# Order of the gathers, the splits and the row numbers around the first expert of a mixture-of-experts stage

## What was changed

The first gather takes the spare quarters ahead of the rows, with a semaphore of its own. TensorE transposes the quarters, does the w1 half of block 0's spare product, transposes the rows, and does the w3 half; six filling matmuls ahead of this go. ScalarE makes all of block 0's high parts before the block. VectorE makes pieces 2 to 4 of block 0 right after the gates' splits, and piece 1 earlier still. The slot factors of blocks 0 and 1 and block 2's one-hot move behind pieces 6 and 7 of block 0. The row numbers for the table, before ahead of block 0, are worked out in block 0 after x_lo of block 1 (first choice) and after block 1's pieces 0 to 3 (second choice). GpSimd issues block 2's gather ahead of the 16 scatters, no longer behind them.

```diff
-        sidg_bank = [[bank[:, 4 * c:4 * c + 4] for c in range(2)] for bank in (pz[1], po, pa_)]
+        sidg_bank = [[bank[:, at0 + 4 * c:at0 + 4 * c + 4] for c in range(2)] for bank, at0 in ((pz[1], 512), (pz[1], 520), (pa_, 0))]
...
@@ -611,17 +611,18 @@
             def first_gather(b):
                 pool.wait_ge(S["first_ok"], 2 * b + 2)
-                for buf, src, ids in ((xgAs[b % 2], x1_dram, firstA), (xgBs[b % 2], x1_quarters, firstB)):
-                    pool.indirect_dma_start(buf[:, :], None, src, bass.IndirectOffsetOnAxis(ids[:, b:b + 1], 0)).then_inc(S["xg_in"], 16)
+                for buf, src, ids, done in ((xgBs[b % 2], x1_quarters, firstB, "xg_in" if b else "xgB_in"), (xgAs[b % 2], x1_dram, firstA, "xg_in")):
+                    pool.indirect_dma_start(buf[:, :], None, src, bass.IndirectOffsetOnAxis(ids[:, b:b + 1], 0)).then_inc(S[done], 16)
             first_gather(0)
-            pool.wait_ge(S["xg_in"], 32)
+            pool.wait_ge(S["xg_in"], 16)
             first_gather(1)
+            pool.wait_ge(S["xgB_in"], 16)
+            pool.wait_ge(S["xtr_ps"], NXR)
+            pool.wait_ge(S["xg_in"], 48)
+            first_gather(2)
             scatter(0)
             scatter(1)
-            pool.wait_ge(S["xtr_ps"], NXR)
-            pool.wait_ge(S["xg_in"], 64)
-            first_gather(2)
...
@@ -659,7 +660,7 @@
                 pool.wait_ge(S["idxq_ok"], b + 1 - DIRECT if ready is None else ready)
                 pool.wait_ge(S["xtr_ps"], NXR * (b - buf))
-                pool.wait_ge(S["xg_in"], 32 * b)
+                pool.wait_ge(S["xg_in"], 32 * b - 16)
...
@@ -1071,22 +1072,24 @@
             spin(8)
             for b in range(2):
                 slot_gates(b)
-            spin(6)
...
-                pe.wait_ge(S["xg_in"], 32 * b + 32)
+                if first_block(b) and rounds == (2,):
+                    pe.wait_ge(S["xgB_in"], 16)
+                else:
+                    pe.wait_ge(S["xg_in"], 32 * b + 16)
...
             def pe_block(b, nxt, buf=0, nbuf=0):
-                pe.wait_ge(S["xTh_ok"], NXR * b + (1 if first_block(b) else NXR))
-                spare_gu(b)
+                if first_block(b):
+                    pe.wait_ge(S["xTh_ok"], 1)
+                    spare_gu(b, 0)
+                    x_transposes(b, (0, 1), buf)
+                    spare_gu(b, 1)
+                else:
+                    pe.wait_ge(S["xTh_ok"], NXR * b + NXR)
+                    spare_gu(b)
                 pe.wait_ge(S["xTl_ok"], 2 * b + 2)
                 rows_gu(b, 0)
...
                 pe.wait_ge(S["hTB_ok"], b + 1)
-                if not first_block(b):
+                if first_block(b):
+                    pe.wait_ge(S["slotF_ok"], 4)
+                    pe.wait_ge(S["padadd_ok"], 4)
+                else:
                     pe.wait_ge(S["yB_ev"], b)
...
@@ -1159,11 +1171,10 @@
             def pe_pass(j):
                 if isinstance(j, int):
                     pe.wait_ge(S["first_ok"], 4)
-                    pe.wait_ge(S["slotF_ok"], 4)
-                    pe.wait_ge(S["padadd_ok"], 4)
+                    x_transposes(0, (2,))
                 else:
                     pe.wait_ge(S["hA_ok"], NE * j)
-                x_transposes(NE * j, ROUNDS_FIRST)
+                    x_transposes(NE * j, ROUNDS_FIRST)
...
-            piece_hi(0, 2)
-            piece_hi(0, 3)
+            for p in range(2, NPIECE):
+                piece_hi(0, p)
...
             def act_block(b, nxt, buf=0, nbuf=0):
-                piece_hi(b, 4)
-                piece_hi(b, 5)
+                if not first_block(b):
+                    piece_hi(b, 4)
+                    piece_hi(b, 5)
...
-                for p in range(6, 10):
-                    piece_hi(b, p)
+                if not first_block(b):
+                    for p in range(6, 10):
+                        piece_hi(b, p)
...
+            piece_lo(0, 1)
...
@@ -1787,7 +1802,7 @@
             def slot_factors(b):
                 bank = sidg_bank[b]
-                dve.wait_ge(S["sidg_ps"], b + 1)
+                dve.wait_ge(S["sidg_ps"], max(2, b + 1))
...
-            row_gates(0)
...
-            row_gates(1)
+            def row_numbers():
+                link(dve.tensor_reduce(rmax[:, :], rpos[:, NT, :], AX.X, ALU.max))
+                link(dve.tensor_scalar(pcmp[:, :], passes[:, :], rmax[:, 0:1], None, ALU.is_lt))
+                link(dve.tensor_reduce(rnp[:, :], pcmp[:, :], AX.X, ALU.add))
+                dve.tensor_scalar(npi[:, :], rnp[:, :], 1.0, None, ALU.add).then_inc(S["route_ok"], 1)
+                link(dve.tensor_scalar(rtmp[:, :, :], rpos[:, 0:NT, :], float(TW), None, ALU.is_ge))
+                for j in range(2, MAXPASS):
+                    link(dve.scalar_tensor_tensor(rtmp[:, :, :], rpos[:, 0:NT, :], float(j * TW), rtmp[:, :, :], ALU.is_ge, ALU.add))
+                link(dve.tensor_tensor(rrow[:, :, :], rpos[:, 0:NT, :], bc(ecol[:, :], NT), ALU.add))
+                link(dve.scalar_tensor_tensor(rrow[:, :, :], rtmp[:, :, :], float((NE - 1) * TW), rrow[:, :, :], ALU.mult, ALU.add))
+                link(dve.scalar_tensor_tensor(rtmp[:, :, :], rrow[:, :, :], -BIG, rmask[:, :, :], ALU.add, ALU.mult))
+                link(dve.tensor_reduce(rr12[:, 0, :], rtmp[:, :, :], AX.X, ALU.min))
+                link(dve.tensor_scalar(rr12[:, 0, :], rr12[:, 0, :], BIG, None, ALU.add))
+                row_gates(0)
+            def row_numbers_second():
+                link(dve.scalar_tensor_tensor(rtmp[:, :, :], rrow[:, :, :], 1.0, rmask[:, :, :], ALU.add, ALU.mult))
+                link(dve.tensor_reduce(rr12[:, 1, :], rtmp[:, :, :], AX.X, ALU.max))
+                link(dve.tensor_scalar(rr12[:, 1, :], rr12[:, 1, :], -1.0, None, ALU.add))
+                row_gates(1)
...
+                row_gates(1)
             def dve_block(b, nxt, buf=0, nbuf=0):
-                piece_lo(b, 4)
+                if not first_block(b):
+                    piece_lo(b, 4)
                 piece_lo(b, 5)
                 dve.wait_ge(S["silB_ok"], b + 1)
                 if not first_block(b):
                     dve.wait_ge(S["hTB_ps"], b)
                 dve.tensor_tensor(hB[:, :], silB[:, :], guB[:, P:2 * P], ALU.mult).then_inc(S["hB_ok"], 1)
-                for p in range(6, NPIECE):
+                piece_lo(b, 6)
+                piece_lo(b, 7)
+                if first_block(b):
+                    slot_hits(2)
+                    slot_factors(0)
+                    slot_factors(1)
+                for p in range(8, NPIECE):
                     piece_lo(b, p)
                 if first_block(b):
                     slot_rows(2)
@@ -1848,8 +1871,12 @@
                 dve.tensor_tensor(hTl[:, :, :], hTA_bank, hTh[:, :, :].bitcast(F32), ALU.subtract).then_inc(S["hTl_ok"], 1)
                 if nxt:
                     x_lo(b + 1)
+                    if first_block(b):
+                        row_numbers()
                     for p in range(4):
                         piece_lo(b + 1, p)
+                if first_block(b):
+                    row_numbers_second()
                 dve.wait_ge(S["rowsA_ps"], 2 * b + 1)
                 if not first_block(b) and not buf:
                     dve.wait_ge(S["y_out"], 32 * b)
...
+                if isinstance(j, int):
+                    for p in range(2, AHEAD + 1):
+                        piece_lo(b0, p)
                 x_lo(b0, ROUNDS_FIRST)
-                if isinstance(j, int):
-                    for p in range(1, AHEAD):
-                        piece_lo(b0, p)
-                    slot_hits(2)
                 experts_of(dve, j, dve_block)
...
```

More of the change, by code:

```diff
@@ L340, in build @@
                   "x1t_ps x1t_ev lg_ps gsum_ok lgm_ps lg_ev rexp_ok route_step mask_ok pos_ps route_ok tokc_ok idb_ok skey_ok oneh_ok idxq_ok sids_ps sids_ok first_ok idl_z idl_st0 idl_st1 idx_in pool_go zrow_in xg_in slot_ok padc_ok gsplit_ok sidg_ps slotF_ok padadd_ok add_ok "
-                  "piece_done raw_done eh_ok el_ok guB_ps silB_ok hB_ok hTB_ps hTB_ok silA_ok hA_ok hTA_ps hTh_ok hTl_ok "
+                  "piece_done raw_done eh_ok el_ok xgB_in silB_ok hB_ok hTB_ps hTB_ok silA_ok hA_ok hTA_ps hTh_ok hTl_ok "
                   "xtr_ps xTh_ok xTl_ok rowsA_ps yA0_ev yA1_ev yB_ev y_out "
@@ L1085, in x_transposes, with spare_gu @@
                     last.then_inc(S["xtr_ps"], 1)
-            def spare_gu(b):
-                for p in range(2 * NF):
+            def spare_gu(b, m=None):
+                for p in range(2 * NF) if m is None else range(NF * m, NF * m + NF):
                     pe.wait_ge(S[f"e_in{p}"], 16 * b + 16)
@@ L1443, in act_block @@
             def act_block(b, nxt, buf=0, nbuf=0):
-                piece_hi(b, 4)
-                piece_hi(b, 5)
+                if not first_block(b):
+                    piece_hi(b, 4)
+                    piece_hi(b, 5)
                 act.wait_ge(S["raw_done"], NPIECE * b + 2 * NF)
```

(20 more changed lines are left out.)

## The computation

```python
x = layer_norm(ALPHA * x + mix, ln1_g[l], ln1_b[l])
ffn = grouped_moe(x, router_w, router_bias, w1[l], w3[l], w2[l])
x = layer_norm(ALPHA * x + ffn, ln2_g[l], ln2_b[l])
# in grouped_moe: gate is 0 but for the two experts chosen for a token
for e in range(N_EXPERTS):
    h = jax.nn.silu(t @ w1[e]) * (t @ w3[e])
    y = y + gate[:, e:e + 1] * (h @ w2[e])
```

## Baseline

| what | us |
|---|---|
| median of 3 runs (991.05 to 992.09) | 991.63 |
| the profiled execution's own time | 985.12 |
| its span | 983.5 |
| TensorE busy | 918.1 (93%) |
| VectorE busy | 609.4 (62%) |
| ScalarE busy | 476.0 (48%) |
| GpSimd busy | 195.0 (20%) |
| TensorE in the chain that ended last | 86% |

### Profiler output for the unedited kernel

How to read it: one execution, slowest core, us unless ns; L and a number is a source line. 1 busy time by engine, 2 the same in 40 slices (tenths; PEclk the granted TensorE clock), 3 DMA queues, 4 the chain that set the end, 5 groups by cost and what they waited for, 6 DMA issues and landing times.

```text
span 983.5 us, 19106 instructions
## 1 busy us (share of the span) xinstructions
PE 918.1 (93%) x7433; PEld 745.6 (76%) x7433; DVE 609.4 (62%) x819; ACT 476.0 (48%) x759; POOL 195.0 (20%) x225
## 2 busy tenths in 40 slices
PE   8999999999999999889999889999999999999930
PEld 6778998986777777668886678888888888888720
DVE  3202823666565754766656887777777777777727
ACT  3312522235554554651213356666666666666624
POOL 3000000000000000030000485333344333342116
PEclk9999999999999999999999799999999999999975
DMA  9301120001100211159332499999999999999555
GB/s 259 67 22 43 43 65 22 1 2 46 41 23 22 58 40 43 39 183 387 130 129 86 100 224 346 358 314 316 317 315 313 318 326 315 321 321 326 159 177 225
DMA packets 102188, 168.22 MB, mean 171 GB/s; under 512 B 25296, under 2 KB 48848, under 8 KB 102128
## 3 DMA queue, kind: packets, MB, share of 16 engines
q1 hardware_dynamic: 88768, 145.05, 43.8%
q0 software_dynamic: 10320, 21.17, 9.1%
q10 hardware_dynamic: 3040, 1.19, 0.5%
HBM read 142.84 MB, written 24.54 MB: 170 GB/s over the span
## 4 chain that ended last, share of the span: by engine, by line
PE 86%; DVE 7%; ACT 3%; DMA 3%; issue 1%; SPq 0%; ACTq 0%; POOLq 0%; DVEq 0%
PE bank L748 14%; PE bank L750 13%; PE bank L749 13%; PE pz L748 7%; PE pz L749 7%; PE pz L750 7%; PE pz L1095 6%; PE pz L1141 3%; PE pz L864 3%; PE bank L942 2%; PE bank L958 2%; PE bank L1084 1%; DVE el L1703 1%; DMA x_row<-in_x_dram 1%; DVE cstat L1877 1%; DVE cx L1882 1%
## 5 line engine op out<-in xcount | busy, mean ns | idle before, releaser
L1703 DVE TENSOR_TENSOR el<-er,eh 128x1024 fp32r<-128x1024 f32 x192 | 225.3, 1222 | 52.1 <-ACT eh L1394 51.3
L1394 ACT ACTIVATE eh<-er 128x1024 fp32r<-128x1024 f32 x192 | 190.5, 1052 | 8.6 <-PE pz L750 8.6
L1635 DVE TENSOR_TENSOR_SCAN Qs<-Qs,own 128x128 f32<-128x128 f32 (+7 forms) x48 | 65.0, 1354 | 69.7 <-ACT Qs L1281 69.7
L748 PE MATMUL bank<-xT_hi,w_hi 128*128 128x512 f32 (+1 forms) x264 | 105.7, 400 | 1.9 <-DVE xT_lo L1520 1.9
L750 PE MATMUL bank<-xT_hi,w_lo 128*128 128x512 f32 (+1 forms) x264 | 101.8, 386 | 0.0
L748 PE MATMUL pz<-eh,xh 128*128 128x512 f32 x256 | 101.7, 397 | 0.0
L749 PE MATMUL bank<-xT_lo,w_hi 128*128 128x512 f32 (+1 forms) x264 | 101.3, 384 | 0.0
L749 PE MATMUL pz<-el,xh 128*128 128x512 f32 x256 | 99.9, 390 | 0.0
L750 PE MATMUL pz<-eh,xl 128*128 128x512 f32 x256 | 99.8, 390 | 0.0
L566 POOL MEMSET rw<- 128x128 f32 x1 | 0.2, 204 | 414.0 <-DVE mix L1628 414.0
L748 PE MATMUL bank<-w_hi,xT_hi 128*128 128x384 f32 x192 | 65.1, 339 | 1.3 <-ACT kteN L1296 1.3
(11 more groups left out here) (289 smaller groups left out, 1793.0 us busy)
## 6 DMA issues: line engine op xcount, KB each, us to landing
er<-in_w_dram SPq DMA_DIRECT2D x192, 512.0 KB, 10.3
w_raw<-in_w_in_dram SPq DMA_DIRECT2D x21, 512.0 KB, 3.9
x_row<-in_x_dram SPq DMA_DIRECT2D x8, 512.0 KB, 9.3
xres<-in_x_dram SPq DMA_DIRECT2D x8, 512.0 KB, 5.3
x_scratch<-x SPq DMA_DIRECT2D x8, 512.0 KB, 2.6
sum_scratch<-x SPq DMA_DIRECT2D x8, 512.0 KB, 4.0
cx<-sum_scratch SPq DMA_DIRECT2D x8, 512.0 KB, 6.4
out_dram<-cx SPq DMA_DIRECT2D x8, 512.0 KB, 2.6
```

The costliest lines, as they stand in the source:

```text
L748: pe.matmul(dst, lh, rh, start=(k == k_first), stop=False)
L1394: act.activation(eh[:, p, :], er[:, p, :], ACT.Copy).then_inc(S["eh_ok"], 1)
L1635: dve.tensor_tensor_scan(Qs[:, h, 0:W][:, ::-1], Qs[:, h, 0:W][:, ::-1], own1[:, T - W:][:, ::-1], 0.0, ALU.mult, ALU.max).then_inc(S["sca ...
L1703: dve.tensor_tensor(el[:, p, :], er[:, p, :], eh[:, p, :].bitcast(F32), ALU.subtract).then_inc(S["el_ok"], 1)
```

## Forecast, written ahead of the run

TensorE was taken to bound the kernel. A start gain of 3.5 to 4.5 us against 8 to 10 us idle for block 3's rows made it end about 7.5 us later, plus perhaps 2 for the clock: 1000.0 us, range 994.5 to 1004.5.

## Measured

New time over old: 1.0065, so slower.

The changed kernel takes 998.18 us (median of 4 runs, 996.97 to 1000.42) against 991.34 us before (4 runs, 990.25 to 992.09): ratio 1.0065, 95% interval 1.0033 to 1.0097, so 6.8 us slower.

The account below looks back on a forecast made before the run.

Parts of the forecast that it names:

- The start gains 3.5 to 4.5 us: Block 0's gate and up products end at 570 to 571 instead of 571.8, VectorE wait gone: 3.5 to 4.5 us gained.
- VectorE makes block 1 some 2 us late: Some 7 us of row-number work falls behind block 1's x_lo, against about 5 us slack: block 1 ends some 2 us late.
- Block 3's rows land near 630: Scatters start near 580.5 instead of 557.21, so block 3's gathered rows land near 630; TensorE wants them at about 620.
- TensorE stands idle for 8 to 10 us: TensorE waits 8 to 10 us for block 3's rows and ends about 7.5 us later than before.
- The clock costs 2 us more: After the wait for block 3's rows, a granted clock of 0.50 may cost 2 us more.
- GpSimd catches up and the loss comes once: GpSimd's cycle of 18 us per block is under TensorE's 24, so the late table costs only once.
- 1000.0 us in all, 8.4 over the kernel before: Whole kernel: 1000.0 us predicted, with chance 0.87 of being slower by over 0.2%.
- The way to a faster kernel, no wait for the table at 989.1 us: Scatters and table return within 12 us of slack, 2.5 us stay gained: 989.1 us; chance of over 0.2% faster 0.08.
- The rival: Raised with the experiments: TensorE's and VectorE's new order, or the clock without six filling matmuls, costs; no chance given.

## Review

### Why the prediction was right, and where it was not

The main cause of the 6.8 us: the change starts GpSimd's 16 scatters of the slot table at 583.0 us of the trace instead of 557.2, because it puts VectorE's row numbers behind block 1's x_lo and the scatters behind block 2's gather. Block 3's rows, which are gathered by that table, are there 50 us after the first scatter, at 633.0: TensorE waits 5.8 us for them, and then works for some microseconds at a lower clock. There is a second effect: the scatters now run while TensorE does the spare products of blocks 1 and 2, whose many short matmuls are then issued slowly, 8.5 us instead of 3.6 in block 2. In the changed kernel the two do not add up. The slow products lie ahead of the wait and are hidden in it; without them TensorE would only have waited about 6 us longer (an estimate: 1.2 and 4.8 us, and GpSimd's way from the scatters to block 3's gather waits for none of these products). They show once the wait is gone.

Gathering block 3's rows without the table took away the wait and brought 998.2 down to 994.0 us; leaving out the scatters, and with them the wait for the table, brought it to 986.1. The kernel before also pays for its scatters, but less: it took 988.1 us without them, and 991.3 and 993.6 with them in two sets of runs (998.6 in a third). By these medians the new order is worth 2.0 us by itself (988.1 to 986.1), the late scatters cost 12.0 (986.1 to 998.2), and the early ones had cost 3.2 (988.1 to 991.3): -2.0 + 12.0 - 3.2 = 6.8. The medians are of different sets of runs, so each term is rough. Two steps stand within one set of runs each: without scatters 994.0 became 986.1 in the changed order, and 993.6 became 988.1 in the kernel before.

The 6.8 itself holds for the one set in which both kernels were timed, with four runs each. In the two later sets 15 of 31 runs of the kernel before (one far outlier left out) took 996.8 us or more, where the changed kernel's own four lay between 997.0 and 1000.4; the changed kernel was not timed there, so how much it loses against those is not known.

- **The start gains 3.5 to 4.5 us.** Right. From the first gather to the end of block 0's gate and up products took 23.95 us instead of 25.46, and the wait of 2.5 us for block 2's slot factors went: 4.2 us together.
- **VectorE makes block 1 some 2 us late.** Right in kind, too large. Without scatters TensorE waited 1.3 us in block 1 for VectorE's hA, the gated values of the 128 rows. In the changed kernel itself only 0.2 us is seen, which fits the slow spare product having given VectorE the time.
- **Block 3's rows land near 630.** Right: the transposes that need them started at 633.0 in a trace that was 2.5 us late before the first gather, so at 630.5 on the time scale of the trace before. The step ahead of it came out as well: the scatters were put at 580.5, and started at 583.0, or 580.5 on that scale.
- **TensorE stands idle for 8 to 10 us.** This term was mis-sized: it waited 5.8. The prediction had TensorE ready near 620; it was ready at 627.0, or 624.5 on the time scale of the trace before. The missing step is the slow issue, which the prediction did not have at all: it took 1.2 and 4.8 us in the spare products of blocks 1 and 2. It came ahead of the wait and was hidden in it, so the point at which the rows land still set the end.
- **The clock costs 2 us more.** Right within a microsecond: the stretch behind the wait took 6.25 us instead of 3.52, with a mean granted clock of 0.66 from 630 to 640 us. The clock is at either 1.2 or 2.4 GHz, so about two thirds of that window ran at the lower.
- **GpSimd catches up and the loss comes once.** Right: no later transpose waited for a gather.
- **1000.0 us in all, 8.4 over the kernel before.** 998.2 and 6.8 were measured, and that they are so near is in part luck. The terms were read from a trace of the kernel before that took 985.1 us and had no slow issue, but were added to the median of its timed runs, 991.6. From trace to trace the change cost 12.8 us (15.3 less the 2.5 ahead of the first gather), 4.4 more than forecast: the rows landed 8.0 us later instead of 7.5, the clock cost 2.7, and some 2 us lie in block 3's spare product and behind it. The timed runs show less, which fits the kernel before being slowed itself in them: in a second trace of it the spare products of blocks 0 and 1 took 4.7 us longer than in the first, and from the first gather to the start of block 4 it took 114.5 us, against 109.3 in the first trace and 120.6 in the changed kernel.
- **The way to a faster kernel, no wait for the table at 989.1 us,** did not come about; and even with that wait taken away the kernel took 994.0 (in another set of runs), and the slow issue stayed in its trace: 9.7 us for block 2's spare product.

The rival, that the new order on TensorE and VectorE costs, is out: with row numbers and scatters early again in the changed kernel it was level with the kernel before (992.5 against 993.6), and with no scatters in either the new order is not slower (986.1 against 988.1). With the scatters' lateness alone put into the kernel before, it took 1011.0 us against 998.6, but by slow issue alone: one spare product took 25.2 us, and no wait for block 3's rows was left. The kernel with early scatters is not faster than the one before; in its trace the row numbers, ahead of the first xl again, made TensorE wait 2.2 us there, so that part of VectorE's time was moved by the change, not saved.

Open: how the scatters slow TensorE's issue. Shown is that the slow issue is there with them and all but gone without them. The traces also show that other transfers stall beside the scatters: of the packets of the queue that brings the weights, 61 took over 1 us from 583 to 608 us in the changed kernel, the longest 3.7 us, against 4 without scatters and 6 in the kernel before, whose scatters ran from 557 to 584 and which had 55 from 560 to 583. The profile page lists instruction transfers as queues of their own on the same DMA engines, the larger with 39 transfers of 0.64 MB together. In the run with late scatters none of these is recorded between the ones that started at 579.77 and 606.23, nearly the whole of the slow product; in the changed kernel the one that started at 608.88, in block 2's slow product, took 3.4 us where the median of the 39 is 1.0. This fits instructions that wait behind the scatters, but a TensorE that is slow for another reason would also ask for them late, so the cause is not shown. The Trainium skill, in "Runtime: NRT & Kernel Launch", section "Instruction fetch mechanics", says that a sequencer refills its instruction memory in blocks of 16 KiB by a DMA queue of its own. The trace agrees on the size (0.64 MB / 39 = 16.4 KB). The Trainium skill also says there that crossing such a block is mostly hidden. The 25.2 us for a product of 3.6 us are far from hidden, if it is this.

### What to carry to other kernels

Work on an engine that looks idle still has a date: before putting it behind something, add up its in-order queue from the first instruction to the consumer (here 50 us from the first scatter to the rows) and hold that against when the consumer will be ready after the change, not before it. When a change is judged by waits alone, also ask which stretch of short instructions the moved transfers will now run beside. And run both kernels with the suspect removed, in one set of runs: it was the pair without scatters that split a gain of some 2 us from a loss that the full kernels only showed as one number. Last, add a forecast to the trace that its terms were read from, and ask first why that trace is faster than the timed runs: here they lay 6 us apart, and the one effect that the prediction lacked costs the kernel before 3 to 5 us of its timed runs.

### What the hardware showed that was not expected

- With the 16 scatters in flight, a stretch of 128 short matmuls with 128 weight loads took up to 25.2 us instead of 3.6. In the changed kernel's slow stretch the matmuls came in groups of one to four, about 0.73 us apart. Stretches of long matmuls (about 0.23 us each) hardly suffer: in the changed kernel block 1's gate and up products took 11.04 us between 586.94 and 597.98, and 11.02 before, although scatters ran all through them. And not every short stretch beside scatters is struck: in the first trace of the kernel before, block 0's spare product took 3.7 us, with the scatters starting in the middle of it.
- Slow issue takes the clock with it: the granted clock was 0.50 from 592 to 602 us in the kernel before with late scatters, where TensorE was doing 24 matmuls in 10 us, and still 0.50 in the window from 608 to 612 us, where it was busy throughout.
- The kernel before, unchanged, ran from 988.8 to 1003.7 us in one set of runs, and from 990.3 to 992.1 in another. A difference of 5 us between sets of runs is weak evidence here; kernels of one set of runs, or whole patterns in the traces, are better.
